# Gated DeltaNet in a hybrid diffusion backbone: transposed matrices in the opposite partition half

## The edit

Chunk c of the transposed matrices (`T`, the attention matrix and its levels, the decay that they are multiplied with, and the solution's `x`, `u` and `kd`) is written to the opposite partition half, `crossed[c]`; `U` and `Y` stay. So `dT` writes the opposite half from the one that it reads, and `dU` the same half; both are now issued in one loop over the heads. `first` also copies `U` across the halves, with eight more matmuls and a copy by ScalarE (`u1`). Keys by token are made a second time in crossed halves (`ktok_x`), with 16 matmuls and two ScalarE copies a layer. GpSimd writes `erb` and `beta_x` crossed. The core of the diff:

```diff
+        crossed = half_rows[::-1]
@@ gdn_keys, TensorE
+                for hf in range(2):
+                    pe.wait_ge(*G.emptied(hf))
+                    for tile in (2 * hf, 2 * hf + 1):
+                        for n in range(2):
+                            for c in range(2):
+                                t = slice(P * tile + CHUNK * c, P * tile + CHUNK * c + CHUNK)
+                                o = 256 * (tile % 2) + P * n
+                                mm = pe.matmul(ps[hf][crossed[c], o:o + P], kq[:, 0, n, t], ident, start=True, stop=True)
+                    mm.then_inc(S["kvT_psum"], 1)
+                    G.filled(hf, "kvtok")
@@ gdn, TensorE
                     elif kind == "first":
...
                         for h in range(4):
+                            o = slice(HD * h, HD * h + HD)
                             for r in half_rows:
-                                mm = pe.matmul(ps[one_][r, HD * h:HD * h + HD], U[r, h, :], ident[r, r],
+                                pe.matmul(ps[one_][r, o], U[r, h, :], ident[r, r], start=True, stop=True)
+                            for c, r in enumerate(half_rows):
+                                mm = pe.matmul(ps[two][r, o], ident[crossed[c], crossed[c]], U[crossed[c], h, :],
                                                start=True, stop=True)
...
                     elif kind == "Y":
...
-                            for r in half_rows:
-                                mm = pe.matmul(ps[one_][r, HD * h:HD * h + HD], AL[d][k - 2][r, h, :], T[d][r, h, :],
+                            for c, r in enumerate(half_rows):
+                                x = crossed[c]
+                                mm = pe.matmul(ps[one_][r, HD * h:HD * h + HD], AL[d][k - 2][x, h, :], T[d][x, h, :],
                                                start=True, stop=True)
                     elif kind == "dTU":
                         pe.wait_ge(S["ym"], G.at("ym", y_at[d]))
-                        if k > 2:
-                            pe.wait_ge(S["us"], G.at("us", u_at[d]))
-                        if k < LEVELS:
-                            for h in range(4):
-                                for r in half_rows:
-                                    mm = pe.matmul(ps[one_][r, HD * h:HD * h + HD], U[r, h, :], Y[d][r, h, :],
-                                                   start=True, stop=True)
-                            mm.then_inc(S["dt_psum"], 1)
-                            t_at[d] = S["ts"], G.filled(one_, "ts")
+                        pe.wait_ge(S["us" if k > 2 else "u1"], G.at("us" if k > 2 else "u1", u_at[d]))
                         pe.wait_ge(*G.emptied(two))
                         for h in range(4):
+                            o = slice(HD * h, HD * h + HD)
+                            if k < LEVELS:
+                                for c, r in enumerate(half_rows):
+                                    mm = pe.matmul(ps[one_][crossed[c], o], U[r, h, :], Y[d][r, h, :],
+                                                   start=True, stop=True)
+                                if h == 3:
+                                    mm.then_inc(S["dt_psum"], 1)
+                                    t_at[d] = S["ts"], G.filled(one_, "ts")
                             for r in half_rows:
-                                mm = pe.matmul(ps[two][r, HD * h:HD * h + HD], Y[d][r, h, :], U[r, h, :],
-                                               start=True, stop=True)
+                                mm = pe.matmul(ps[two][r, o], Y[d][r, h, :], U[r, h, :], start=True, stop=True)
                         mm.then_inc(S["du_psum"], 1)
                         u_at[d] = G.filled(two, "us")
@@ gdn, ScalarE
                         sc.copy(T[d].rearrange("p a b -> p (a b)"), ps[one_][:, 0:256]).then_inc(S["t0"], G.up("t0"))
+                        sc.copy(Us[d][i % 2].rearrange("p a b -> p (a b)"), ps[two][:, 0:256]).then_inc(
+                            S["u1"], G.up("u1"))
```

More of the change, by code:

```diff
@@ L160 @@
     "gx", "g_act", "g", "gscan_psum", "eg",
-    "gr", "dec_psum", "decE", "decB", "dtb", "qg", "erb", "kd", "ke", "kk_psum", "at_out", "kk_out", "u0", "masked",
+    "gr", "dec_psum", "decE", "decB", "dtb", "qg", "erb", "kd", "ke", "kk_psum", "at_out", "kk_out", "u0", "u1", "masked",
     "t0", "y_psum", "ym", "dt_psum", "ts", "du_psum", "us", "x_psum", "x_out", "ru_psum", "gdn_u", "ro_psum",
@@ L253, in build @@
         erb = gflat[:, 64:96].rearrange("p (a b c) -> p a b c", a=2, b=TILES)
+        beta_x = gflat[:, 96:128].rearrange("p (a b) -> p a b", a=TILES)
         flag = sb("flag", [1, 1], I32)
@@ L299, in build @@
         kvtok = ar(KQ + 4096, TILES, 512)
+        ktok_x = ar(KQ + 2048, TILES, 256)
         cv = ar(UN + 11264, 6, 2, 256)
@@ L767, in gdn @@
                         pe.wait_ge(*G.emptied(rec))
-                        for r in half_rows:
-                            mm = pe.matmul(ps[rec][r, 0:256], lt[d][r, r],
+                        for c, r in enumerate(half_rows):
+                            mm = pe.matmul(ps[rec][crossed[c], 0:256], lt[d][r, r],
                                            Gr[d][r, :, :].rearrange("p a b -> p (a b)"), start=True, stop=True)
@@ L788, in gdn @@
                                     if tile_needed(layer, tile):
-                                        mm = pe.matmul(ps[rec + p_][r, P * pair:P * pair + P], kq[h, 0, pair, t],
+                                        mm = pe.matmul(ps[rec + p_][crossed[c], P * pair:P * pair + P], kq[h, 0, pair, t],
                                                        kq[h, :, pair, t], start=True, stop=True)
                                     else:
-                                        mm = pe.matmul(ps[rec + p_][r, P * pair:P * pair + HD], kq[h, 0, pair, t],
+                                        mm = pe.matmul(ps[rec + p_][crossed[c], P * pair:P * pair + HD], kq[h, 0, pair, t],
                                                        kq[h, 0, pair, t], start=True, stop=True)
@@ L801, in gdn @@
                         pe.wait_ge(*G.emptied(one_))
+                        pe.wait_ge(*G.emptied(two))
                         for h in range(4):
+                            o = slice(HD * h, HD * h + HD)
                             for r in half_rows:
-                                mm = pe.matmul(ps[one_][r, HD * h:HD * h + HD], U[r, h, :], ident[r, r],
+                                pe.matmul(ps[one_][r, o], U[r, h, :], ident[r, r], start=True, stop=True)
+                            for c, r in enumerate(half_rows):
+                                mm = pe.matmul(ps[two][r, o], ident[crossed[c], crossed[c]], U[crossed[c], h, :],
                                                start=True, stop=True)
@@ L807, in gdn @@
                         t_at[d] = S["t0"], G.filled(one_, "t0")
+                        u_at[d] = G.filled(two, "u1")
                     elif kind == "Y":
@@ L839, in gdn @@
                         for h in range(4):
-                            for r in half_rows:
-                                mm = pe.matmul(ps[one_][r, HD * h:HD * h + HD], U[r, h, :],
+                            for c, r in enumerate(half_rows):
+                                mm = pe.matmul(ps[one_][crossed[c], HD * h:HD * h + HD], U[r, h, :],
                                                kvtok[r, tile, 256 + HD * h:256 + HD * h + HD], start=True, stop=True)
@@ L865, in gdn @@
                             for p_, h in enumerate(half_rows):
-                                mm = pe.matmul(ps[rec + p_][r, HD * pair:HD * pair + HD], xk[h, pair, r],
+                                mm = pe.matmul(ps[rec + p_][crossed[c], HD * pair:HD * pair + HD], xk[h, pair, r],
                                                S_[h, d, pair, :], start=True, stop=True)
@@ L871, in gdn @@
                         c = k if d == 0 else 1 - k
-                        r = half_rows[c]
+                        r, x = half_rows[c], crossed[c]
                         pe.wait_ge(S["gdn_u"], G.at("gdn_u", x_at[d, "u"]))
@@ L882, in gdn @@
                                 q = 2 * pair + p_
-                                mm = pe.matmul(ps[rec][h, P + HD * pair:P + HD * pair + HD], kd_[r, q, :],
-                                               ubuf[r, d, HD * q:HD * q + HD], start=True, stop=True)
+                                mm = pe.matmul(ps[rec][h, P + HD * pair:P + HD * pair + HD], kd_[x, q, :],
+                                               ubuf[x, d, HD * q:HD * q + HD], start=True, stop=True)
                         if needed:
@@ L888, in gdn @@
                                     q = 2 * pair + p_
-                                    pe.matmul(ps[rec][h, HD * pair:HD * pair + HD], ubuf[r, d, HD * q:HD * q + HD],
-                                              pt[r, q, :], start=True, stop=True)
+                                    pe.matmul(ps[rec][h, HD * pair:HD * pair + HD], ubuf[x, d, HD * q:HD * q + HD],
```

(21 more changed lines are left out.)

## What the kernel has to compute

```python
gam = jnp.cumsum(gc, axis=-1)
dec = jnp.exp(jnp.where(tri, gam[..., :, None] - gam[..., None, :], -jnp.inf))
a_mat = jnp.where(strict, bc[..., :, None] * dec * jnp.einsum('bhtd,bhsd->bhts', kc, kc), 0.0)
rhs = jnp.concatenate([bc[..., None] * vc, (bc * jnp.exp(gam))[..., None] * kc], axis=-1)
sol = lax.linalg.triangular_solve(a_mat + eye, rhs, left_side=True, lower=True, unit_diagonal=True)
u = sol[..., :dv] - jnp.einsum('bhsd,bhde->bhse', sol[..., dv:], S)
qk = jnp.einsum('bhtd,bhsd->bhts', qc, kc) * dec
o = jnp.exp(gam)[..., None] * jnp.einsum('bhtd,bhde->bhte', qc, S) + jnp.einsum('bhts,bhse->bhte', qk, u)
S = jnp.exp(g_end)[..., None] * S + jnp.einsum('bhsd,bhse->bhde', kc * jnp.exp(g_end - gam)[..., None], u)
```

## Baseline

| | |
|---|---|
| time, median of 3 runs | 2228.9 us (2227.36 to 2235.43) |
| profiled execution, its own time | 2236.36 us |
| its span | 2234.6 us |
| granted TensorE clock, mean of the span | 0.954 |
| TensorE busy | 2104.9 us (94%) |
| VectorE busy | 456.0 us (20%) |
| ScalarE busy | 368.2 us (16%) |
| 333 to 470 us (gated DeltaNet of layer 0 and the start of GLA) | TensorE 121.40 us busy, VectorE 67.67, ScalarE 40.20, GpSimd 52.63 |
| 1190 to 1337 us (the same stretch of layer 1) | TensorE 132.79 us busy, VectorE 71.85, ScalarE 53.39, GpSimd 60.35 |

### Its profile

How to read it: one execution, slowest core, us unless ns; L and a number is a source line. 1 busy time by engine, 2 the same in 40 slices (tenths; PEclk the granted TensorE clock), 3 DMA queues, 4 the chain that set the end, 5 groups by cost and what they waited for, 6 DMA issues and landing times.

```text
span 2234.6 us, 58033 instructions
## 1 busy us (share of the span) xinstructions
PE 2104.9 (94%) x26890; PEld 1451.5 (65%) x26890; DVE 456.0 (20%) x1059; ACT 368.2 (16%) x825; POOL 159.8 (7%) x234
## 2 busy tenths in 40 slices
PE   6999789889999999999988897899999999999997
PEld 2565458744444444445655686787887878789986
DVE  1056435511000000011554353200000000000000
ACT  3013433312000000002144232310000000000000
POOL 0002036110000000000011440000000000000000
PEclk8999789979999999999998898899999999999999
DMA  9222440062222222222333502299999999999995
GB/s 342 57 76 66 151 152 4 7 176 62 80 75 76 75 75 75 75 75 57 85 103 116 151 4 62 71 370 349 346 367 343 366 348 364 350 353 366 362 363 217
DMA packets 216214, 403.01 MB, mean 180 GB/s; under 512 B 12192, under 2 KB 82848, under 8 KB 215840
## 3 DMA queue, kind: packets, MB, share of 16 engines
q1 hardware_dynamic: 215968, 399.23, 51.8%
HBM read 398.13 MB, written 1.05 MB: 179 GB/s over the span
## 4 chain that ended last, share of the span: by engine, by line
PE 90%; ACT 3%; DMA 3%; DVE 2%; issue 2%; POOL 0%; SPq 0%; DVEq 0%; POOLq 0%; ACTq 0%
PE ps L1159 19%; PE ps L1022 14%; PE ps L1215 10%; PE ps L621 7%; PE ps L1041 7%; PE ps L617 4%; PE ps L996 4%; DMA ring<-in_w_mod 2%; PE ps L556 2%; PE ps L814 2%; PE ps L1165 2%; PE ps L832 2%; PE ps L825 1%; PE ps L1187 1%; PE ps L572 1%
## 5 line engine op out<-in xcount | busy, mean ns | idle before, releaser
L1159 PE MATMUL ps<-ring,arena 128*32 128x256 f32 x7936 | 446.4, 379 | 2.3 <-issue 1.6
L1159 PEld LDWEIGHTS ps<-ring,arena 128*32 128x32 f32 x7936 | 358.9, 110 | 70.3 <-issue 6.4
L1022 PE MATMUL ps<-aT,ring 128*128 128x512 f32 x704 | 305.3, 597 | 3.4 <-ACT aT L1323 3.4
L1022 PEld LDWEIGHTS ps<-aT,ring 128*128 128x128 f32 x704 | 135.1, 192 | 173.6 <-issue 173.1
L1215 PE MATMUL ps<-ring,arena 128*32 128x256 f32 x4224 | 234.7, 379 | 0.6 <-issue 0.6
L1215 PEld LDWEIGHTS ps<-ring,arena 128*32 128x32 f32 x4224 | 185.9, 110 | 42.7 <-issue 2.2
L621 PE MATMUL ps<-aT,ring 128*128 128x512 f32 (+1 forms) x448 | 171.8, 543 | 6.1 <-ACT aT L1323 6.1
L2022 DVE SCALAR_TENSOR_TENSOR hT<-ps,mcol,hT 128x256 f32<-128x256 f32 x104 | 43.6, 478 | 536.5 <-PE ps L1130 312.2
L1041 PE MATMUL ps<-arena,ring 128*128 128x512 f32 x352 | 151.3, 593 | 1.6 <-DVE arena L2041 1.6
L621 PEld LDWEIGHTS ps<-aT,ring 128*128 128x128 f32 x448 | 85.9, 194 | 89.3 <-issue 81.2
L1041 PEld LDWEIGHTS ps<-arena,ring 128*128 128x128 f32 x352 | 66.9, 190 | 86.0 <-issue 83.6
(11 more groups left out here) (246 smaller groups left out, 2014.2 us busy)
## 6 DMA issues: line engine op xcount, KB each, us to landing
ring<-in_moe_gu SPq DMA_DIRECT2D x352, 512.0 KB, 6.3
ring<-in_moe_down SPq DMA_DIRECT2D x176, 512.0 KB, 5.9
ring<-in_w_mod SPq DMA_DIRECT2D x96, 512.0 KB, 6.8
ring<-in_w_in SPq DMA_DIRECT2D x44, 512.0 KB, 3.7
ring<-in_ffn_gu SPq DMA_DIRECT2D x44, 512.0 KB, 3.5
ring<-in_ffn_down SPq DMA_DIRECT2D x22, 512.0 KB, 3.2
ring<-in_w_out SPq DMA_DIRECT2D x8, 512.0 KB, 12.1
ring<-in_w_out SPq DMA_DIRECT2D x16, 256.0 KB, 10.5
```

The lines of the kernel that those rows point to most:

```text
L1022: mm = pe.matmul(ps[banks[2 * u + x]][:, :], w[:, k4, P * x:P * x + P], aT[:, k, :], start=(k == 0), stop=(k == KD - 1))
L1159: mm = pe.matmul(out, x, ring[:, s[0]:s[0] + 2, c0:c0 + P], start=first, stop=(k == KD - 1), skip_group_check=True)
```

## Forecast, written ahead of the run

TensorE was taken to set the pace: of 24 us freed in dT and dU pairs about 13 stay, less 7 for additions leaves 6 us gained, so 2222.5 us; range 2211 to 2232.

## Timing with the edit

New time over old: 1.0039, so close to no change.

| | before | after |
|---|---|---|
| time, median of 11 runs each | 2228.45 us (2216.78 to 2235.43) | 2237.61 us (2231.64 to 2245.18) |
| ratio | | 1.0039 (95% interval 1.0022 to 1.0055) |
| profiled execution, its own time and span | 2236.36 us, 2234.6 us | 2235.78 us, 2234.0 us |

What follows compares the result with a forecast made beforehand.

Steps and rivals of the forecast that it cites:

- What bounds the stage: TensorE, and its chain has no holes.: Where the change acts, TensorE sets the pace: its matmul groups follow directly, and the 128 dT instructions waited for nothing.
- A dT and dU pair falls from 0.93 to 0.55 us, 24 us in all.: At each level, four quadrants instead of two speed up dT and dU; 64 pairs free 24 us of TensorE time.
- VectorE's updates then gate the next level and take back half.: Between dT and the next level's Y, the wait falls on VectorE's updates; of 24 us about 13 stay.
- Additions cost 7 us.: Doubled tile openings: 1 us, their second ScalarE copy delaying Y: 3 us, second set of keys: 3 us.
- The strongest way to the other side: VectorE already sets the pace at most levels, 2234 us.: VectorE sets the pace at most levels: only 4 us of gain stay, all 9 us of additions count; no own chance.

Runs made afterwards that it cites:

- the stream: Kernel before plus, ending layer 0's gated DeltaNet, 384 matmuls on four tiles, 256 waits on a reached semaphore, 384 matmuls on two tiles: 2289.6 us against 2230.9.

## Afterwards

### Why the prediction was wrong

The prediction was 2222.5 us, 6 us faster; measured were 2237.6 against 2228.5 us, ratio 1.0039 (1.0022 to 1.0055), outside the range. **Main cause: TensorE gets its instructions in blocks of 256, one in 3.5 to 4.0 us at best, and small matmuls on two tiles (64x64 quadrants of the array) use one up in 3.7 us. Four tiles only end each block sooner and wait longer for the next: idle time that ends just after a block has landed grew from 6.9 to 22.4 us.** The gain is so close to nothing that the additions alone, put on the kernel before, cost the same 1.0041 (1.0024 to 1.0058) as the whole change.

- *What bounds the stage: TensorE, and its chain has no holes.* Half right. TensorE was busy for 94.5 of 99.5 us in layer 0, but the holes that it had, 0.3 to 0.5 us every 4.2 us between 405 and 418 us, were the sign of the second limit right beneath the first. I read the idle time of 0.0 at the dT matmuls as the whole stage's.
- *A dT and dU pair falls from 0.93 to 0.55 us, 24 us in all.* This is the step that failed: it priced the pair by its time in the array alone and put the delivery of its instructions at nothing. The pair did become that fast while its instructions were at hand: the changed kernel ran two pairs, but for five instructions, in 1.0 us at 403 us, and TensorE's busy time fell by 21 us over both layers, with the doubled openings (the first products of each token tile) in it. But my price came from a group of 14 matmul instructions, far shorter than a block of 256. In a stream of 384 matmuls that waits for no other engine, four tiles took 21.8 us, because after every 256 instructions TensorE stood still for 1.2 to 1.9 us; two tiles took 23.9, and about 22.4 had their clock been as high. At 3.67 us a block, the 6136 TensorE instructions recorded in layer 0's gated DeltaNet after the change (matmuls, weight loads and waits) take 88 us at least, by estimate; the stretch took 99.5, and my 24 us off both layers would have needed about that bound.
- *VectorE's updates then gate the next level and take back half.* Right in kind. Matmuls of Y waited for the T update for at most 0.1 us before, and for 3.3 us in layer 0 and 4.0 us in layer 1 after, 7 us in all, not the 11 us that I deducted. The idle time that ends shortly after an instruction block has landed grew by twice that, by 15.5 us.
- *Additions cost 7 us.* Nearly right: put alone on the kernel before, they made it 1.0041 times as long, 9 us. In the traces, the second set of keys by token cost 4 to 5 us instead of 3, and the doubled openings about 2 instead of 4. The added TensorE instructions themselves have to be delivered too, but no run priced that apart.
- *A cost by way of the clock.* The forecast had no such term. In layer 1's gated DeltaNet the granted clock stood at its lower level, 0.50 (1.2 GHz), for 11.8 us after the change and 3.5 before; the two added stretches began about 1 us after idle times of 3.2 and 1.8 us of TensorE. By estimate this cost about 4 us in that trace. Over whole executions the mean clock was the same, 0.953 to 0.960 in 11 after the change and 0.952 to 0.961 in 29 of the kernel before, so this cost is not shown for the median.
- *The strongest way to the other side: VectorE already sets the pace at most levels, 2234 us.* Its sum (9 us of additions in full, 4 us of gain) is 5 us slower, the lower edge of what was measured, and the additions did count in full; but it put the lost gain down to VectorE alone, and VectorE explains the smaller part.

The Trainium skill's page "TensorEngine Tiling (Array Packing)", section "Theoretical Speedup", gives up to 2x for a dimension of 64 or less. Within one block the stream agrees: 14.8 ns between matmul instructions on four tiles, 29.2 on two, both at a granted clock of 1.00. Across blocks it is 28.4 against 29.2. The Trainium skill's page "Runtime: NRT & Kernel Launch", section "Instruction fetch mechanics", says that instructions are refilled in 16 KiB blocks of 256, the next while the current one executes, and that the crossing is mostly hidden. The block size is that of the trace, and the next transfer did start while TensorE was executing. The crossing is hidden at two tiles (no gaps in 23.9 us) but not at four, where it took 1.2 to 1.9 us of every 3.67; there the measurement decides.

What stays open: what the last 3 us of the added idle time are (26 us in all, of which 15 ended with an instruction block and 7 with the T update). Blocks landed every 4.3 us in the stage before and every 4.1 to 4.2 after, 0.5 us more than in the stream; between 400 and 420 us the next transfer started some 2 us after TensorE had resumed, in the stream mostly after 1.1, and no run shows why. The longest idle time, 3.2 us at 1249 us, is among the 22.4 us: it ended 1.6 us after a block had landed, but weight loads filled the DMA engines then (293 GB/s), and whether they delayed the block was not tried. Nor was it tried to hold the same matmul work in fewer instructions, which would show directly that their number is what counts.

### What to carry to other kernels

Before making short matmuls faster, count instructions: in this kernel TensorE could not go faster than one block of 256 (matmuls, weight loads and waits together) in about 3.7 us, with four tiles at work too. A price read from a group far shorter than a block leaves out the wait for the next; take it from a run of several hundred instructions, at the same granted clock, or look whether idle time labelled "issue" already comes back at an even beat beside transfers of the instruction queue. If it does, fewer and larger matmuls are what may help; no run here tried that.

### What the runs showed of the hardware

- TensorE's instructions came in transfers of 16,384 bytes. From one resumption to the next passed 3.5 to 4.0 us in the stream: 1.1 to 1.7 us to the start of the next transfer, 0.9 to 1.4 us for it, 1.2 to 1.5 us from its landing to the next matmul. So only one block was on its way at a time, even with the other DMA queues at rest.
- With dT and dU on different 64x64 tiles of the array, TensorE overlapped eight matmuls of one with eight of the other although the program issued them one group after the other.
- A TensorE wait on a semaphore that was long reached took 54 ns (256 in 13.9 us), against 7.4 ns for a matmul or weight load from a full block.
- After 13.7 us in which TensorE only ran waits, the granted clock was 0.50 (1.2 GHz), and the first 3.4 us of matmuls on two tiles started one instruction in 54 ns; at 1.00 (2.4 GHz) it was one in 29.2 ns.
